# Copying 36 second-layer weight units to the bf16 scratch from memory to memory during the fourth slot

### What does this kernel compute?

```python
D_MODEL, SEQ, DEPTH, D_IN, D_FF = 1024, 2048, 2, 2560, 2816
for l in range(DEPTH):
    h = rmsnorm(x, norm_mix_pre[l])
    (a_b, a_c, a_u, b_p, c_q, c_f, c_i, c_g, d_a, d_g) = jnp.split(h @ w_in[l], 10, axis=-1)
    ...   # gated conv, multi-scale pooling, HGRN2 and a conv module make ya, yb, yc, yd
    mix = jnp.concatenate([ya, yb, yc, yd], axis=-1) @ w_out[l]
    x = x + rmsnorm(mix, norm_mix_post[l])
    h = rmsnorm(x, norm_ffn_pre[l])
    ff = (jax.nn.silu(h @ w_gate[l]) * (h @ w_up[l])) @ w_down[l]
    x = x + rmsnorm(ff, norm_ffn_post[l])
```

### Which lines change?

In the pass g = 4, the first of layer two, the gate and up units 0 to 17 (36 units) are no longer stored from SBUF; instead each is copied from its f32 source in memory to the bf16 scratch in memory, by a transfer that GpSimd issues after every second weight load of slot 3, on the same queue. Pass 4 then loads them as bf16 from the scratch. Units 18 to 21 are stored in pass 4. Besides, GpSimd's first weight load waits for four of the eight parts of the first tile of x instead of all eight.

```diff
+AHEAD = 18
...
 def wants_store(g, kind, i, *piece):
     t = g % NTILE
     if kind in ("in", "out"):
         return t == 0
+    if kind in ("gate", "up") and g >= NTILE:
+        return t == 0 and i >= AHEAD
     first = kind in ("gate", "up") and i % 9 < 8
     return t == (0 if first else 1)
...
+            begin = 28 + 2 * 96
+            names = [(NTILE, kind, j) for j in range(AHEAD) for kind in ("gate", "up")]
+            ahead = dict(zip(range(begin, begin + 96, 2), names))
...
+            def copy_ahead(name):
+                n = len(stored)
+                src, copy, w = source(name)
+                pool.wait_ge(wb_out[n % NWB], ("wb", n - NWB))
+                pool.dma(copy, src).then_inc(wb_out[n % NWB], ("wb", n))
+                stored[(name[0] // NTILE,) + name[1:]] = n
...
-            for k in range(8):
+            for k in range(4):
                 pool.wait_ge(x_in[0][k], ("x", 0))
             for i, (name, slot) in enumerate(units):
...
+                if unit_key in stored:
+                    pool.wait_ge(wb_out[stored[unit_key] % NWB], ("wb", stored[unit_key]))
                 pool.dma(WR[:, slot, 0:w], copy if unit_key in stored else src).then_inc(w_in_slot[slot], name)
+                if i in ahead:
+                    copy_ahead(ahead[i])
```

### What does the profiler show before the change?

One profiled execution on the slowest core, in us unless ns is written; L12 is line 12 of the kernel. 1 busy time (PEld: TensorE's weight loads), 2 busy tenths in 40 slices (PEclk: granted clock), 3 DMA queues, 4 the chain that ended last, 5 costly groups with the idle time before them and its releaser, 6 DMA issues.

```text
span 1773.1 us, 38032 instructions; the slowest of 8 cores (1762.5 to 1773.1 us)
## 1 busy us (share of the span) xinstructions
PE 1634.5 (92%) x14064; PEld 1307.9 (74%) x14064; DVE 844.2 (48%) x1790; ACT 756.2 (43%) x1182; POOL 516.8 (29%) x966
## 2 busy tenths in 40 slices
PE   4666999999999999999999979999999999999995
PEld 3444877888778787788778756788877888778884
DVE  5455554345533564355552635527464357435312
ACT  2445273533635326443455323644363532744111
POOL 2312433223234222223323333323222422222220
PEclk9867999999999999999999989999999999999998
DMA  9924998776569754349846998857656885434542
GB/s 211 229 60 107 216 203 184 116 215 193 148 150 210 228 158 143 118 150 230 234 116 169 200 247 200 155 117 195 197 158 126 197 277 156 130 120 135 181 130 100
DMA packets 128564, 301.71 MB, mean 170 GB/s; under 512 B 23424, under 2 KB 36864, under 8 KB 128384
## 3 DMA queue, kind: packets, MB, share of 16 engines
q0 software_dynamic: 92192, 246.67, 57.6%
q1 hardware_dynamic: 36192, 52.60, 9.5%
HBM read 282.48 MB, written 70.97 MB: 199 GB/s over the span
## 4 chain that ended last, share of the span: by engine, by line
PE 73%; ACT 6%; DVE 6%; SPq 6%; DMA 5%; issue 4%; DVEq 0%; ACTq 0%; POOL 0%; POOLq 0%
PE pf L94 45%; PE pm L94 27%; SPq L130 6%; ACT L100 3%; DMA XB<-x 2%; DMA WR<-w_in_u 1%; DVE FFR L103 1%; DMA UDX<-FFR 1%; DVE HF L111 1%; DVE NTMP L111 1%; ACT RSTM L100 1%; ACT TMPF L100 1%; DVE MR L114 1%; DVE MR L103 1%; DMA XB<-xT 1%
## 5 line engine op out<-in xcount | busy, mean ns | idle before, releaser
L94 PE MATMUL pf<-HF,WR 128*128 128x272 bf16 x5632 | 682.7, 280 | 18.7 <-ACT TMPF L100 9.8
L94 PEld LDWEIGHTS pf<-HF,WR 128*128 128x128 bf16 x5632 | 546.3, 98 | 132.6 <-issue 30.3
L130 POOL DMA_DIRECT2D WR<-wb x520 | 279.5, 539 | 742.2 <-PE pf L94 450.2
L94 PE MATMUL pf<-ACTB,WR 128*128 128x272 bf16 x2816 | 335.8, 279 | 0.4 <-DMA WR<-w_down_u 0.4
L94 PEld LDWEIGHTS pf<-ACTB,WR 128*128 128x128 bf16 x2816 | 273.2, 98 | 52.3 <-issue 1.8
L94 PE MATMUL pm<-H,WR 128*128 128x272 bf16 x2304 | 287.6, 283 | 23.3 <-DMA WR<-w_in_u 10.5
L94 PEld LDWEIGHTS pm<-H,WR 128*128 128x128 bf16 x2304 | 226.3, 99 | 79.4 <-issue 35.2
L103 DVE TENSOR_TENSOR ACTB<-pf,TMPF 128x544 bf16<-128x544 f32 x176 | 127.2, 723 | 281.5 <-PE pf L94 200.1
L100 ACT ACTIVATE TMPF<-pf 128x544 f32<-128x544 f32 x176 | 109.4, 622 | 242.0 <-PE pf L94 240.3
L100 ACT ACT_TABLE_LOAD x125 | 160.4, 1283 | 120.0 <-PE pm L94 73.9
L100 ACT ACTIVATE MR<-pm 128x544 f32<-128x544 f32 (+4 forms) x184 | 94.0, 523 | 197.9 <-PE pm L94 197.6
(11 more groups left out here) (118 smaller groups left out, 1329.6 us busy)
## 6 DMA issues: line engine op xcount, KB each, us to landing
WR<-wb POOLq DMA_DIRECT2D x488, 256.0 KB, 3.6
wb<-WR POOLq DMA_DIRECT2D x176, 256.0 KB, 6.7
WR<-w_down_u POOLq DMA_DIRECT2D x64, 256.0 KB, 6.0
WR<-w_gate_u POOLq DMA_DIRECT2D x48, 256.0 KB, 6.3
WR<-w_up_u POOLq DMA_DIRECT2D x48, 256.0 KB, 6.5
WR<-w_in_u POOLq DMA_DIRECT2D x40, 256.0 KB, 9.3
XB<-xT SPq DMA_DIRECT2D x32, 272.0 KB, 9.4
x<-FFR SPq DMA_DIRECT2D x32, 272.0 KB, 11.0
```

The costliest lines, as they stand in the source:

```text
L94: return Ins(self.h and self.h.matmul(out, lhsT=lhsT, rhs=rhs, start=start, stop=stop))
L130: return Ins(self.h and self.h.dma_start(out=out, in_=in_))
```

### How fast was the old version?

| | |
|---|---|
| time, median of 3 runs | 1779.79 us (1775.75 to 1779.99) |
| profiled execution, its own time | 1774.67 us |
| its span | 1773.1 us on the slowest core; 1762.5 to 1773.1 us over the eight |
| TensorE matmul busy | 1634.5 us, 92% of the span |
| mean granted TensorE clock | 0.973 on the slowest core |
| DMA queue of the weights | 57.6% of 16 engines' span |
| transfers of that queue from 985 to 1150 us | 45 loads with a cast, 40 stores, 20 loads of bf16 |
| the same from 575 to 760 us | 81 loads of bf16 |
| feed-forward of passes 2 and 4 | in slots 3 and 5, which begin near 590 and 1005 us |

### What happened to the run time?

The edit cost 0.54% of the run time.

The kernel became slower: 1788.22 us against 1777.57 us before (medians of six runs each), ratio 1.0054, 95% interval 1.0043 to 1.0066. The profiled execution took 1788.71 us, its span 1786.7 us on core 0.

A forecast was written before the change was run, and what follows sets the result against it. The prediction took TensorE to bound the kernel almost everywhere, waiting for DMA only where queues are crowded. Its terms, 15 - 4 + 2 = 13 us gained, gave 1767 us, range 1757 to 1778.

The forecast's parts named there:

- The relief of slot 5: Slot 5: taking out 36 stores and the casts of 36 loads frees some 60 us of DMA time, gaining 15 us.
- the charge for slot 3: Slot 3: receiving 36 copies lifts the DMA share from 0.53 to about 0.9, costing 4 us.
- The price of a copy: Slot 3: each copy takes an estimated 1.7 us, as a load with a cast, together 61 us.
- The rival named in the prediction: Slot 3: copies taking 3 us or more saturate it; late tile, clock drop, stalled loads; about 1790 us; slower given 0.10.
- The earlier first weight load: GpSimd's first weight load, waiting for four of eight parts of the first x tile: worth 1 to 2 us.

### Why was the prediction wrong?

The main cause: the copies run in the first part of the fourth slot (slot 3), where the DMA engines had little time to spare. Before the change the 16 engines were at 90% or more from 586 to 609 us, the very stretch in which the next tile of x comes in, so the first ten copies pushed that tile back by 15 us, and the 26 that follow, in the crowd behind it, pushed back the spread of the conv inputs. With the copies left out (the 36 units are then loaded from layer one's scratch rows, of the same size) the kernel took 1756.7 us, with them 1788.2; with the same 36 copies begun 24 loads later it took 1764.7. So 24 of their 31.5 us (20 of 28, when each kernel is compared with the kernel before as timed beside it) is the price of the place, not of the copies.

- **The relief of slot 5 was right and a little undersized.** The prediction counted 15 us there, for a tile of x that lands in time and a clock that stays up. From the first write of `HF` (the input of the feed-forward, written at the end of a mixer) to the last write of the next pass the slot went from 228.6 to 208.6 us, its clock from 0.96 to 1.00, and the kernel with the relief and without the copies was 19.2 us faster than before. Only 32 of the 36 stores lay there, though: units 8 and 17 of gate and up were stored in a layer's second pass, which is slot 6.
- **The step that failed is the charge for slot 3.** The prediction took the DMA share there, 0.53 on average over 210 us, added 61 us of copies over 155 us, called the result a crowd about half as dense as the one taken from slot 5, and charged 4 us. The slot lost 30.6 us. By the prediction's own sums the crowd was not half as dense: 61 us of copies came in against some 60 us that left slot 5, and the share that it expected, 0.9, is above the 0.82 at which slot 5 lost 15 to 20 us. No row stood behind the 4 us. The price of a copy was about right: the 576 packets of the 36 copies took 64.1 us of 16 engines, 1.8 us a copy (2.0 us from 575 to 640 us), against 1.7 predicted. The mean was the mistake: the share over the slot rose only to 0.76, but it was 0.72 from 575 to 600 us and 0.83 from 600 to 620 us before, and 1.00 and 0.97 with the copies in.
- **First half of the loss, the tile of x.** It delayed the start of the mixer by 15.5 us. The first ten copies alone, which stand ahead of the point where GpSimd waits for the tile, delayed it by 15.2 us and made the kernel 14.7 us slower than with none; their packets took 21.3 us of 16 engines, part of it in the gap before the tile. A charge by share of the copies would have been 9 us. The loss reaches TensorE through ScalarE, which squares the parts of the tile and evaluates the gates of the feed-forward in one order: it waited 22.8 us for parts of x, and the feed-forward matmuls waited 13.6 us for gates.
- **Second half, the spread of the conv inputs.** The stretch from the start of the mixer to the last conv matmul grew by 15.1 us, the pieces of the spread landing after 12.7 us (median) instead of 2.7. With the first ten copies alone it did not grow at all, so the 26 that follow and the backlog behind the late tile make it. With the copies begun later the weights landed after 6.5 us instead of 14.8 in that stretch (3.0 before), so most of the backlog was gone, and 7.8 us were left of the loss. GpSimd holds its loads at gate unit 10 until the tile has landed (25 us with the copies); with that hold taken out the loss also shrank, by 7.2 us, while the tile came 9.2 us later, and the kernel was 0.86% slower than before. A part is TensorE's clock: with waits of 4.72 and 6.16 us for the spread it was granted 0.62 from 685 to 702 us, a mix of its two levels of 1.2 and 2.4 GHz, and the conv matmuls took 634 ns instead of 379.
- **The rival named in the prediction had the right place and a wrong reason.** It said that slot 3 would inherit the late tile and the clock drop if a copy took 3 us or more, for 1790 us. Slot 3 did inherit both, at 1.8 us a copy. Nor does the size of their packets explain the loss: in packets of 2 KB instead of 16 KB the spread's pieces landed after 6.9 us, but the slot stayed as long and the kernel took 1784.1 us. These copies took 2.3 us each against 2.0 in the same stretch, so a small gain from the packets may be hidden.
- **The earlier first weight load**, counted as 1 to 2 us, can't be seen: the first feed-forward input is written at 163.7 us before and at 163.2 after, and from core to core that time differs by more. It was not tried alone.

What stays open is how the 7.8 us that the spread still loses with the later copies divide between bytes and packets; small packets and the later start were not tried together.

### What carries over to other kernels?

Before moving transfers into a slot because its DMA share is low, cut that slot into stretches of 20 us or so and look where its own urgent transfer lands; a mean of 0.53 held 23 us of full engines here, and there copies of 21 us made 15 us of delay. Look also at what stands behind that transfer in the program order of each engine: here the wait of ScalarE for the tile stopped matmuls that do not read it. Work that may be done at any time goes behind the last urgent transfer of a slot, not at the slot's start. A gain read from the crowded place can be right to a few microseconds and still be lost to the place that receives the work, so that place has to be costed with the same care.

### What was not expected of the hardware?

A copy of 128 rows of 4 KB from memory to memory, with a cast to bf16, went as 16 packets of 16 KB (written side), as many as there are DMA engines; with the order of the rows permuted it went as 128 packets of 2 KB. A large packet took 1.2 us at its fastest and 2.0 us on average from 575 to 640 us. The transfer time of a copy differed little, 2.0 against 2.3 us, but the small transfers of the spread landed almost twice as late behind the large packets, 12.7 against 6.9 us.
